# Sparse attention stage with the two heads of a pair side by side, gated probabilities transposed once, and values as the stationary operand

**Trace summary.** The page is one execution under the profiler, slowest core; times in us unless marked ns, Lnnn a source line. Parts: engine busy times, 40 slices in busy tenths (PEclk is TensorE's granted clock), DMA queues, the critical chain, the costliest instruction groups (busy, mean ns, idle before and its releaser), DMA issues.

```text
span 2722.0 us, 28891 instructions
## 1 busy us (share of the span) xinstructions
PE 2616.2 (96%) x11716; PEld 2095.5 (77%) x11716; DVE 1263.5 (46%) x1857; ACT 868.2 (32%) x1366; POOL 353.5 (13%) x274
## 2 busy tenths in 40 slices
PE   8999999999999999999999968999999998999998
PEld 6877788888787777788888846888887766888886
DVE  5644433333322254443333366555335776555522
ACT  5322332222232234343222223222223444322221
POOL 1200011100200010111110042111011231111100
PEclk9999999999965589699999978999999999999999
DMA  4121122222320010022222212222232110222222
GB/s 142 51 78 62 62 93 94 95 93 93 129 92 16 16 32 24 1 70 87 96 96 90 96 39 78 93 93 91 91 104 78 47 47 32 93 93 93 91 94 71
DMA packets 59797, 206.69 MB, mean 76 GB/s; under 512 B 7856, under 2 KB 8240, under 8 KB 59152
## 3 DMA queue, kind: packets, MB, share of 16 engines
q1 hardware_dynamic: 57600, 193.43, 21.5%
q0 software_dynamic: 2064, 11.40, 1.2%
HBM read 202.71 MB, written 2.10 MB: 75 GB/s over the span
## 4 chain that ended last, share of the span: by engine, by line
PE 89%; DVE 6%; issue 2%; POOL 1%; ACT 1%; DMA 1%; POOLq 0%; SPq 0%; DVEq 0%
PE bank L384 23%; PE bank L385 22%; PE bank L386 22%; PE bank L1240 4%; PE bank L1259 3%; PE bank L1248 3%; PE bank L434 1%; PE bank L435 1%; PE bank L436 1%; PE bank L1989 1%; POOL square_sum L497 1%; PE bank L2007 1%; PE bank L1218 1%; PE bank L1271 1%; DVE hgrn_diff_and_q_dec L1012 1%
## 5 line engine op out<-in xcount | busy, mean ns | idle before, releaser
L384 PE MATMUL bank<-x_hi,weight_hi 128*128 128x512 f32 x1824 | 754.6, 414 | 20.8 <-DVE x_lo L597 9.2
L385 PE MATMUL bank<-x_hi,weight_lo 128*128 128x512 f32 x1824 | 732.1, 401 | 0.0
L386 PE MATMUL bank<-x_lo,weight_hi 128*128 128x512 f32 x1824 | 731.9, 401 | 0.0
L368 DVE TENSOR_TENSOR weight_lo<-weight_raw,weight_hi 128x1024 fp32r<-128x1024 f32 (+1 forms) x372 | 463.7, 1248 | 531.9 <-ACT weight_hi L360 531.4
L360 ACT ACTIVATE weight_hi<-weight_raw 128x1024 fp32r<-128x1024 f32 (+1 forms) x372 | 381.1, 1025 | 460.0 <-PE bank L386 396.8
L384 PEld LDWEIGHTS bank<-x_hi,weight_hi 128*128 128x128 f32 x1824 | 350.0, 192 | 112.0 <-issue 22.0
L386 PEld LDWEIGHTS bank<-x_lo,weight_hi 128*128 128x128 f32 x1824 | 349.1, 191 | 85.4
L385 PEld LDWEIGHTS bank<-x_hi,weight_lo 128*128 128x128 f32 x1824 | 349.9, 192 | 79.2 <-issue 3.1
L497 POOL TENSOR_TENSOR square_sum<-square_sum,square 128x512 f32<-128x512 f32 x56 | 81.5, 1455 | 668.9 <-ACT square L488 667.5
L1511 DVE CUSTOM_DVE_ANT_0 nsa_probs<-bank,nsa_bias 128x128 f32<-128x128 f32 (+3 forms) x128 | 62.8, 491 | 160.3 <-PE bank L1240 159.5
L1259 PEld LDWEIGHTS bank<-nsa_v,nsa_turned 128*128 128x128 f32 x640 | 117.5, 263 | 0.7 <-DVE nsa_turned L1521 0.5
(11 more groups left out here) (373 smaller groups left out, 3880.6 us busy)
## 6 DMA issues: line engine op xcount, KB each, us to landing
weight_raw<-in_weights SPq DMA_DIRECT2D x332, 512.0 KB, 3.5
weight_raw<-in_weights SPq DMA_DIRECT2D x32, 384.0 KB, 3.0
cmp_w<-in_cmp_w POOLq DMA_DIRECT2D x2, 2048.0 KB, 9.8
nsa_bias<-in_alibi POOLq DMA_DIRECT2D x8, 512.0 KB, 3.9
residual<-in_x SPq DMA_DIRECT2D x8, 256.0 KB, 6.3
out<-weight_raw SPq DMA_DIRECT2D x6, 256.0 KB, 2.1
weight_raw<-in_weights SPq DMA_DIRECT2D x4, 304.0 KB, 2.7
ret_decay<-in_ret_decay POOLq DMA_DIRECT2D x1, 1024.0 KB, 5.1
```

Source lines behind the costliest of these rows:

```text
L368: e.tensor_tensor(k.w_lo[u % SLOTS][:, 0:n * c], k.raw[:, u % SLOTS, 0:n * c], k.w_hi[u % SLOTS][:, 0:n * c].bitcast(F32), SUB).then_inc(k ...
L384: e.matmul(bank, hi[:, i, :], x_hi[:, at, :], start=(at == 0), stop=False)
L385: e.matmul(bank, lo[:, i, :], x_hi[:, at, :], start=False, stop=False)
L386: product = e.matmul(bank, hi[:, i, :], x_lo[:, at, :], start=False, stop=(at == p.tiles - 1))
```

**Starting point.**

- median of 3 executions: 2727.02 us (2709.27 to 2727.96)
- profiled execution, its own time: 2723.87 us
- span of the profile: 2722.0 us
- TensorE busy: 2616.2 us (96%)
- VectorE, ScalarE, GpSimd busy: 1263.5, 868.2, 353.5 us
- mean granted TensorE clock: 0.934 of full speed
- slices of the span (68 us each) 13 to 17: clock 6, 5, 5, 8, 9 tenths

**Computes.**

```python
def odd_mixer(h, w_in, cmp_pos_k, cmp_pos_v, cmp_w1_k, cmp_w2_k, cmp_w1_v, cmp_w2_v, w_out):
    ...
    H, G, d = NSA_HEADS, NSA_KV_GROUPS, NSA_HD
    R = H // G
    q, kc, vc, ks, vs, kw, vw, gl = split_cols(h @ w_in, ODD_COLS)
    q = q.reshape(b_, t_, H, d) * (d ** -0.5)
    ...
    k_cmp = compress_blocks(kvh(kc), cmp_pos_k, cmp_w1_k, cmp_w2_k)
    v_cmp = compress_blocks(kvh(vc), cmp_pos_v, cmp_w1_v, cmp_w2_v)
    nc = k_cmp.shape[1]
    ...
    slopes = alibi_slopes(H).reshape(G, R)
    gates = jax.nn.sigmoid(gl.astype(jnp.float32)).reshape(b_, t_, H, 3)
    ...

    def block(args):
        n, qb, gb = args
        qg = qb.reshape(b_, Q_BLOCK, G, R, d)
        t = n * Q_BLOCK + jnp.arange(Q_BLOCK)
        s_c = jnp.einsum('bqgrd,bcgd->bgrqc', qg, k_cmp, preferred_element_type=f32)
        dist_c = (t[:, None] - c_end[None, :]).astype(f32)
        valid_c = dist_c >= 0
        s_c = jnp.where(valid_c, s_c - slopes[None, :, :, None, None] * dist_c, NEG_INF)
        p_c = jax.nn.softmax(s_c, axis=-1) * valid_c
        o_c = jnp.einsum('bgrqc,bcgd->bqgrd', p_c, v_cmp.astype(f32))
        p_slc = jnp.einsum('bgrqc,cj->bgqj', p_c, overlap)
        ...
        _, idx = lax.top_k(score, n_sel)
        kg = gather(k_sb, idx)
        vg = gather(v_sb, idx)
        s_s = jnp.einsum('bqgrd,bgqnld->bgrqnl', qg, kg, preferred_element_type=f32)
        ...
        s_s = jnp.where(dist_s >= 0, s_s - slopes[None, :, :, None, None, None] * dist_s, NEG_INF)
        p_s = jax.nn.softmax(s_s.reshape(b_, G, R, Q_BLOCK, -1), axis=-1).reshape(s_s.shape)
        o_s = jnp.einsum('bgrqnl,bgqnld->bqgrd', p_s, vg.astype(f32))
        ...
        s_w = jnp.einsum('bqgrd,bkgd->bgrqk', qg, kwb, preferred_element_type=f32)
        s_w = jnp.where(valid_w, s_w - slopes[None, :, :, None, None] * dist_w.astype(f32), NEG_INF)
        p_w = jax.nn.softmax(s_w, axis=-1)
        o_w = jnp.einsum('bgrqk,bkgd->bqgrd', p_w, vwb.astype(f32))
        g5 = gb.reshape(b_, Q_BLOCK, G, R, 3)
        o = g5[..., 0:1] * o_c + g5[..., 1:2] * o_s + g5[..., 2:3] * o_w
        return o.reshape(b_, Q_BLOCK, H * d)

    ...
    out = lax.map(block, (jnp.arange(nq), qblocks, gblocks))
    out = out.transpose(1, 0, 2, 3).reshape(b_, t_, H * d)
    return out.astype(h.dtype) @ w_out
```

**Modification.** A step now takes both heads of a pair: the scores of one query tile are issued in turn for the two heads, whose keys and queries lie on rows 0 to 63 and 64 to 127, into two banks; the query projection always uses bank 0. Each pair has five steps of two or four tiles, and the query projection of the next pair is placed between them, 2, 2, 1 and 3 tiles. After the exponential, VectorE forms gate over sum, and GpSimd multiplies the probabilities by it. The transposes put 512 query columns for one block of keys in a bank (20 blocks in 5 banks per branch), and ten copies of 512 columns per pair take them out. The values of a block of keys are stationary (64 columns for one head, the second head on columns 64 to 127), the turned probabilities of up to 512 queries move, and all three branches of both heads accumulate in bank 7, already by features. `nsa_out`, its additions and its transposes are gone; ScalarE and VectorE round bank 7 straight into the operand of the output projection. The compressed branch is handled pair by pair. A branch's values are issued one to two steps after its transposes, in the next pair's steps.

```diff
+                    queries = stage == "odd" and 5 <= len(self.projections[stage]) - 1 < 5 + NSA_HEADS // 2
+                    p.bank = 0 if queries else at % ring
+                    at += 0 if queries else 1
...
-        self.nsa_out = self.tile("nsa_out", [P, TT, NSA_HEADS * NSA_HD], F32, outer)
-        self.nsa_probs = self.tile("nsa_probs", [P, 5, T], F32, work)
+        self.nsa_probs = self.tile("nsa_probs", [P, 5, 2, T], F32, work)
-        self.nsa_turned = self.tile("nsa_turned", [P, 3, T], F32, work)
+        self.nsa_turned = self.tile("nsa_turned", [P, 5, T], F32, work)
...
+NSA_STEPS = (((0, 3, 0),), ((0, 2, 0), (0, 0, 384)), ((0, 1, 0), (1, 1, 256)), ((1, 3, 0),), ((1, 2, 0), (1, 0, 384)))
+NSA_TILES_AFTER = (2, 6, 10, 12, 16)
+NSA_PLACE = {(a, t): (s, column) for s, step in enumerate(NSA_STEPS) for a, t, column in step}
+QUERY_TILES = (2, 2, 1, 3, 0)
...
+def turn_blocks(u):
+    if u < 2:
+        return [(u, t, 0, P * t) for t in range(TT)]
+    if u < 4:
+        return [(u - 2, t, 1, P * (t - 1)) for t in (1, 2, 3)] + [(u - 2, 3, 3, 3 * P)]
+    return [(z, t, 2, 2 * P * z + P * (t - 2)) for z in range(2) for t in (2, 3)]
+def turns_at(n, s):
+    old = [[(n - 1, 0, 3), (n - 1, 0, 4)], [(n - 1, 1, 0), (n - 1, 1, 1)], [(n - 1, 1, 2), (n - 1, 1, 3), (n - 1, 1, 4)], [], []][s] if n else []
+    new = [[(n, "scores")], [], [], [(n, "probs")], [(n, 0, 0), (n, 0, 1), (n, 0, 2)]][s] if n < NSA_PAIRS else []
+    return old + new
...
+        self.at, self.bank, self.by, self.taken, self.before = at, (1, 6)[at % 2], by, taken, before
...
-    def scores(i):
...
-        for j, (x, key) in enumerate(((k.nsa_q_hi, k.nsa_k_hi), (k.nsa_q_hi, k.nsa_k_lo), (k.nsa_q_lo, k.nsa_k_hi))):
-            product = e.matmul(k.bank[2 + i % 2][:, 0:keys], x[rows, n % 3, P * t:P * (t + 1)], key[rows, a, grp, 0:keys], start=(j == 0), stop=(j == 2))
...
-    def values(i):
...
-        for j in range(t + 1):
-            out = e.matmul(k.bank[6 + a][:, P * t + NSA_HD * z:P * t + NSA_HD * (z + 1)], k.nsa_turned[:, i % 3, P * j:P * (j + 1)], k.nsa_v[:, j, vc],
-                           start=(j == 0), stop=(j == t))
...
+    def scores(n, s):
+        grp, step = 2 * n // NSA_R, 5 * n + s
         w.wait_ge(k.S["q_lo_ready"], n + 1)
         w.wait_ge(k.S["key_by_act"], 12)
+        if step > 1:
+            w.wait_ge(k.S["nsa_least"], tiles_after(step - 2))
+        for a, t, column in NSA_STEPS[s]:
+            keys = P * (t + 1)
+            for i, (x, key) in enumerate(((k.nsa_q_hi, k.nsa_k_hi), (k.nsa_q_hi, k.nsa_k_lo), (k.nsa_q_lo, k.nsa_k_hi))):
+                for z in range(2):
+                    rows = slice(64 * z, 64 * z + 64)
+                    product = e.matmul(k.bank[2 + 2 * (step % 2) + z][:, column:column + keys], x[rows, n % 2, P * t:P * (t + 1)],
+                                       key[rows, a, grp, 0:keys], start=(i == 0), stop=(i == 2))
+        product.then_inc(k.S["nsa_scores"], 1)
+    def turn(n, a, u):
+        bank = bank_of((n, a, u))
+        w.wait_ge(k.S["nsa_scaled"], 16 * n + (NSA_TILES_AFTER[2] if a == 0 else 16))
+        for z, t, j, column in turn_blocks(u):
+            slot, keys = NSA_PLACE[a, t]
+            turned = e.transpose(bank[:, column:column + P], k.nsa_probs[:, slot, z, keys + P * j:keys + P * (j + 1)], k.ident[:, :])
+        turned.then_inc(k.S["nsa_turned"], 1)
...
+    def compressed_turn(n):
+        bank = bank_of((n, "probs"))
+        w.wait_ge(k.S["cmp_masked"], 2 * (n + 1))
         for t in range(TT):
+            turned = e.transpose(bank[0:64, P * t:P * (t + 1)], k.cmp_probs[:, n % 2, t, :, :].rearrange("p z c -> p (z c)"), k.ident[:, :])
+        turned.then_inc(k.S["nsa_turned"], 1)
+    def values_after(*keys):
+        for key in keys:
+            w.wait_ge(k.S["nsa_taken_by_" + TURNS[key].by], TURNS[key].taken)
+    def block_values(n, a, j, z, slot, columns):
+        grp = 2 * n // NSA_R
+        vc = slice(KVW * a + NSA_HD * grp, KVW * a + NSA_HD * (grp + 1))
+        return e.matmul(k.bank[7][64 * z:64 * z + 64, P * j:T], k.nsa_v[:, j, vc], k.nsa_turned[:, slot, columns], start=False, stop=(a == 1 and j == 2))
+    def first_values(n, a):
+        if a == 0:
+            w.wait_ge(k.S["o_lo_ready"], O_FROM["odd"] + n)
+            values_after((n, "probs"))
+            e.matmul(k.bank[7][:, :], k.v_cmp[0:64, 2 * n // NSA_R, :, :].rearrange("p r d -> p (r d)"), k.square[0:64, n % 2, :], start=True, stop=False)
+        values_after((n, a, 0), (n, a, 1))
+        for z in range(2):
+            out = block_values(n, a, 0, z, z, slice(0, T))
+        out.then_inc(k.S["nsa_values"], 1)
+    def other_values(n, a):
+        values_after((n, a, 2), (n, a, 3), (n, a, 4))
+        for z in range(2):
+            block_values(n, a, 1, z, 2 + z, slice(0, 3 * P))
+        for z in range(2):
+            block_values(n, a, 3, z, 2 + z, slice(3 * P, T))
+        for z in range(2):
+            out = block_values(n, a, 2, z, 4, slice(2 * P * z, 2 * P * (z + 1)))
+        out.then_inc(k.S["nsa_values"], 1)
...
     def attention():
+        for n in range(NSA_PAIRS + 1):
+            queries = feature(6 + n) if n + 1 < NSA_PAIRS else iter(())
+            for s in range(5):
+                for key in turns_at(n, s):
+                    if key[1] == "scores":
+                        compressed_scores(n)
+                    elif key[1] == "probs":
+                        compressed_turn(n)
+                    else:
+                        turn(*key)
+                if n < NSA_PAIRS:
+                    scores(n, s)
+                if n and s < 4:
+                    (first_values if s % 2 == 0 else other_values)(n - 1, s // 2)
+                for _ in range(QUERY_TILES[s]):
+                    next(queries, None)
...
-        pe_to_features(k, e, w, "odd", k.nsa_out, t)
...
+    def exponentials(n, s):
+        for i, (a, t, column) in enumerate(NSA_STEPS[s]):
+            for z in range(2):
+                x = k.nsa_probs[:, s, z, column:column + P * (t + 1)]
+                w.wait_ge(k.S["nsa_least"], tile_count(n, s, i, z))
+                e.activation(x, x, ACT.Exp, bias=nsa_stat(k, 0, n, a, z, t), scale=-1.0, accum_out=nsa_stat(k, 1, n, a, z, t)).then_inc(k.S["nsa_exp"], 1)
+    def take(n, a, u):
+        turn = TURNS[n, a, u]
+        slot_free(k, w, n, a, u)
+        w.wait_ge(k.S["nsa_turned"], turn.at + 1)
+        e.activation(k.nsa_turned[:, u, :], k.bank[turn.bank][:, :], ACT.Copy).then_inc(k.S["nsa_taken_by_act"], 1)
...
+    def round_output(n):
+        w.wait_ge(k.S["nsa_values"], 4 * (n + 1))
+        e.activation(k.odd_o_hi[:, n, :], k.bank[7][:, :], ACT.Copy).then_inc(k.S["o_hi_ready"], 1)
...
+    def least(n, s):
+        step = 5 * n + s
+        w.wait_ge(k.S["nsa_scores"], step + 1)
+        w.wait_ge(k.S[f"alibi_loaded{n % 2}"], 16 * (n // 2 + 1))
         if n:
+            w.wait_ge(k.S["nsa_turned"], TURNS[n - 1, 0 if s < 2 else 1, 4].at + 1)
+        for a, t, column in NSA_STEPS[s]:
+            keys = P * (t + 1)
+            for z in range(2):
+                e.tensor_tensor_reduce(k.nsa_probs[:, s, z, column:column + keys], k.bank[2 + 2 * (step % 2) + z][:, column:column + keys],
+                                       k.nsa_bias[:, n % 2, z, T - keys:T], 1.0, 3.0e38, ADD, ALU.min,
+                                       nsa_stat(k, 0, n, a, z, t)).then_inc(k.S["nsa_least"], 1)
...
+    def share(step):
...
+        w.wait_ge(k.S["nsa_exp"], tiles_after(step))
+        e.reciprocal(inv, k.nsa_stats[:, n % 2, 1, base:base + count]).then_inc(k.S["nsa_share"], 1)
+        w.wait_ge(k.S["nsa_share"], 2 * step + 1)
+        e.tensor_tensor(grid, grid, gates, MUL).then_inc(k.S["nsa_share"], 1)
...
     def attention():
+        for n in range(NSA_PAIRS + 1):
+            queries = feature(6 + n) if n + 1 < NSA_PAIRS else iter(())
+            for s in range(5):
+                if 0 < 5 * n + s <= 5 * NSA_PAIRS:
+                    share(5 * n + s - 1)
+                if n < NSA_PAIRS:
+                    if s == 2:
+                        compressed_share(n)
+                    if s == 4 and n + 1 < NSA_PAIRS:
+                        scaled_to(k.normed[:, (n + 1) % 2, :], 6 + n)
+                for key in turns_by(n, s, "dve"):
+                    if key[1] == "scores":
+                        take_compressed(n)
+                    else:
+                        take(*key)
+                if s == 4:
+                    if n + 1 < NSA_PAIRS:
+                        low_queries(n + 1)
+                    if 0 < n < NSA_PAIRS:
+                        low_output(n - 1)
+                if n < NSA_PAIRS:
+                    least(n, s)
+                    if s == 0:
+                        compressed_least(n)
+                for _ in range(QUERY_TILES[s]):
+                    next(queries, None)
+        low_output(NSA_PAIRS - 1)
...
+    def scale(step):
+        n, s = step // 5, step % 5
```

(120 more changed lines are left out.)

353 lines of the change are left out of this document (130 added, 223 removed).

**Effect.** The kernel now needs 3.8% less time.

The kernel after takes 2617.45 us (median of 4 executions, 2617.13 to 2619.2) against 2726.2 us before (4 executions, 2709.27 to 2727.96): a ratio of 0.9616, 95% interval 0.9577 to 0.9654, or 109 us less. The profiled execution took 2619.2 us, its span is 2617.1 us, and the mean granted clock is 0.960 where it was 0.934.

The account below looks back on a forecast made before the run. TensorE was taken to bound the sparse attention, much of it at half clock. Eight pairs of 26 us plus 12 make 220 against 367; 2727 - 147 + 22 = 2602 us, range 2540 to 2680.

Parts of the forecast that it names:

- Scores and values that overlap: Sparse attention: a pair's scores, about 10 us, fall to 4 or 5; values, up to 10, to 4 or 5.
- 22 to 26 us of TensorE work per pair: Sparse attention after the change: TensorE work left per pair of heads at the full clock, 22 to 26 us.
- The forecast's price for the old values: Sparse attention before: eight records of values took 1.00 us, so a pair's 80 take up to 10 us.
- The loop of VectorE and ScalarE: Sparse attention: VectorE's share waits for ScalarE's exponentials and precedes its next minimum; 25 us per pair, 26 used in the sum.
- The clock: Sparse attention: denser matmuls hold the full clock except in the first and last pair; 22 us given back.
- filling and draining the pipeline of pairs: Sparse attention: 12 us added to eight pairs of 26 us, making 220 us.
- the old stage: Sparse attention before the change, with the transposes: taken as 367 us, against 220 after, 147 us less.
- The rival: Sparse attention: VectorE-ScalarE-GpSimd loop idles TensorE, clock at 0.50, 48 us a pair, kernel 2756 us; slower by over 1%: 0.04.

**Why the forecast of 2602 us was right, and which terms were off.**

**The outcome.** The change made the kernel 109 us faster, 106 of them in the sparse attention (375 to 269 us). By the traces these are three terms. In the stage before, TensorE's 1679 records at the rate of a full-clock stretch (255 in 40 us) are 263 us of work, it stood still for 2.5 us, and the rest, 110 us, is what the low clock cost. In the stage after it stood still for 49 us and was at half speed for 269 x 2 x 0.16 = 86 us; its streams take 1.8 to 1.9 times as long there, so the low clock cost an estimated 40 us, and 180 us of work remain. So work fell by some 83 us, the clock's cost by some 70, and 46 were given back by standing still. The split between the first two is good to about 10 us: 8 pairs of 23.6 us would be 189 us of work, but the last pair has no query projection beside it. The main cause is double: less work for TensorE, mostly by matmuls that overlap on the halves of the array, and, nearly as large, a granted clock that rose from 0.68 to 0.84 of full speed in the stage.

**The forecast held.** The range of 2540 to 2680 us contains 2617, and the direction was right. It foresaw 125 us of gain, and 109 were measured. The number came closer than its terms below: two of them were off by 42 us together to the one side and two by 23 us to the other, and that they cancel in part is luck.

**Scores and values that overlap.** The forecast read off the differential attention of the same program that scores on the two row halves overlap, and supposed the same of values on the two column halves. Both happen. With both heads sent to one half of the array the kernel after took 2672 us, 55 more; with the scores alone on one half 2654, with the values alone 2641. The forecast of 22 to 26 us of TensorE work per pair met 23.6. The Trainium skill, "TensorEngine Tiling (Array Packing)", section "Key Properties", says that different tiles can load weights and multiply in parallel. These traces agree: two float32 matmuls of 512 columns on the two column halves took 1.08 us from first start to last end, the same two on one half 1.93. The forecast's price for the old values was a little high: their eight records run 1.00 us from first start to last end, but the next matmul starts after 0.81 us, so a pair's 80 cost about 8 us and not 10.

**The loop of VectorE and ScalarE: mis-sized.** The forecast had 26 us per pair with the waits, because VectorE's share waits for ScalarE's exponentials; without the clock it was 23.6 + 5.4 = 29, 24 us more over 8 pairs. Of the 5.4 us, 4.1 lie at one place. VectorE's copy that frees a bank stands behind the exponentials of the pair's last step, and TensorE waits for it. With that copy moved ahead of the minima of the last step the wait was 1.1 us and the kernel took 2583 us, 35 less: some 12 of them standing still, the rest time at half speed.

**The clock: the step that was wrong in kind.** The forecast gave back 22 us for half speed in the first and the last pair alone; it cost about 40 us, mostly in stretches of some 10 us at 0.50, one behind each of the seven stops. And it took the full clock for a gift of the new matmuls. The old kernel with nothing changed but the order of its units (the two heads of a query tile next to each other) took 2639 us, 93 less than before, with 0.96 in place of 0.68 in the stage; with the scores issued six in a row in the old order it took 2638. Two heads' scores issued in turn, but without overlap, took 2618, the time of the whole change. The work of the first of these is that of before, and that of the last some 14 us less (1686 records at 271 in 40 us are 249 us, against 263). So the clock's part, and more of it than the change got, was to be had without overlap, stationary values or any new step. With the two heads' scores issued in turn and overlapping on the row halves, and nothing else changed, the old kernel took 2586 us. The whole change, which has that overlap too, is 32 us slower; its values by features, scaling on GpSimd and new order of copies cost that much net, the stop and the clock behind it included. With the one copy moved the whole change comes to 2583 us and is level.

**The remaining terms.** The forecast took 12 us for filling and draining the pipeline of pairs. Nothing of it is left beside 8 pairs of 29 us (269 - 8 x 29 - 40 = -3), since the last pair is short: 15 us better. It took 367 us for the old stage, and 375 were measured: 8 more to gain. The forecast's 125 us of gain, less 24 for the loop and 18 for the clock, plus 15 and 8, are the 106 us.

**The rival.** The forecast's way to the slow side, TensorE idle by the loop and a clock at 0.50 throughout, came true for 10 of each 34 us. It did not spread: each time the clock was back at 1.00 by the end of the query projections behind the stop.

**Still open.** What exactly the clock wants isn't shown, only that each of three small changes of order brings it back. Nor is it shown which part of the whole change raised its clock to 0.84; the overlap isn't it, as without any the stage had 0.84 too. With the stop cut to 1.1 us the clock still fell in some pairs; which stretch causes that wasn't isolated. The part of GpSimd's scaling in the loop, 17 us per pair, wasn't tried by itself. The measurements with both heads on one half compute other results (the second head's scores are then the first's, or most of its values are lost), with as many matmuls of the same shapes.

**What to carry to other kernels.**

Where TensorE is always busy but its granted clock is 0.50, try the order first, by swapping two loops or by issuing the scores of two units at once, before rebuilding anything: here either brought 93 us. Measure a rebuild against that kernel and not against the throttled one. Where K or M is 64, send independent matmuls to the two halves in turn, for float32 too. After such a rebuild, look for the one stop per period in the chain of waits, since a copy behind someone else's wait can cost the stop and the clock behind it: here 35 us.

**What the runs showed of the hardware.**

- The clock stayed at 0.50 (1.2 GHz) for 120 us in which TensorE was busy in every microsecond; the same instructions in another order ran at 0.96. The Trainium skill, "TensorE: Matmul & The Clock Gate", Part 1, tells of the half-rate state as that of an idle engine and of the full rate as that of a busy one. Here the trace doesn't agree, if busy is what the profile counts as busy: it was 120.00 of 120.00 us at 0.50.

```profile
840.00:960.00 120.00, 120.00 (x419) 94.49 (x418) 32.82 (x103) 31.54 (x87) 6.05 (x6) 0.50 0.06 18
980.00:1100.00 120.00, 120.00 (x744) 93.97 (x743) 58.13 (x184) 54.05 (x154) 16.78 (x15) 1.00 0.09 27
```

- These two stretches are from one execution of the kernel before, windows as above. The clock came back at 973 us of the span, in a row of units like those ahead of it and 8 us before the first matmul of the compressed values, and stayed up for over 120 us. What tipped it there isn't known.
- That the old kernel was near the edge shows in its own times too: one execution of 21 beside the experiments took 2680 us, the others 2721 to 2740.
- After a stop of 4.1 us the next work ran at 0.50 for 10 us; after one of 1.1 us in the same place, with the copy moved, the next work ran at full speed for over 2 us and fell to half only then.
- A TENSOR_SCALAR on GpSimd took up to 1570 ns for 128x512 float32; VectorE copies that much out of PSUM in 690 ns.
